# Eight more value products behind the Gram matrices, and low-rank products on 128 rows, in an RWKV-7 / GLA step on eight cores

## The chip, the cores and the metric

One Trainium2 chip, all eight of its cores. Each core computes its own slice of the tokens in one launch; the cores do not exchange anything. The metric is the device time in microseconds of the slowest core. Cores 0 to 3 are one die, 4 to 7 the other.

## The reference

One layer of a decoder with two mixers side by side, for a prompt of 1024 tokens and eight sample tokens, in fp32, followed by a SwiGLU block. Cut to what matters here:

```python
proj = xn @ lp['w_in']                       # r, k, v, w_lo, a_lo | q, k, v, g_lo, gates of GLA
r, k, v, w_lo, a_lo = split_cols(shifted, SHIFT_SIZES)      # shifted: mixed with the token before
w_log = -softplus(-(w0 + tanh(w_lo) @ w2)) - 0.5;  decay = exp(-exp(w_log))
a = sigmoid(a0 + a_lo @ a2)
kk = k * k_k, normalised per head of 64
# per token: S = S*w - (S kk) (a kk)^T + v k^T ;  o = S r
out = (sigmoid(gA) * norm(o) + sigmoid(gB) * gla) @ w_o;  h += out;  h += SwiGLU(norm(h))
```

`w2` and `a2` have 64 rows each: the products W (decay) and A (rate) contract over 64 channels.

## The kernel before

The model width of 1024 is worked in `NP` = 8 pairs of heads, 128 channels each. Tokens lie along the free axis, in three banks of 342, 342 and 341 columns (`XB`, `TB`); `KT` = 8 is the number of 128-row parts of a contraction over 1024. Keys and values of a pair are products of a weight split in a high and a low fp32r part with inputs split the same way (`wide`, `split_mm`): one step of one part is three matmuls of 342 columns. W, A and N (head sums of the squared key) are single plain fp32 products for each bank.

After the norm and the GLA heads (to 340 us of the span) the kernel goes through the pairs. For each pair `i` three things follow one another on TensorE:

* the **chunk loop** of pair `i-1` in `SLOTS` = 32 slots. In every second slot `chunk_step` multiplies the 64x64 states of the two heads by the chunk's map; VectorE adds the rest (line 1461) and gives the next state. Between the slots TensorE does products of pair `i` from the list `PRODUCTS`, spread by `slots()` over the 32 slots by their column cost. Slots are also program positions on ScalarE and VectorE: `first_phase(i, s)` places tanh, exponentials, scan, scaling and shift work relative to the slot in which a product ends (`ENDS`);
* the **Gram matrices** of pair `i` (`gram`, 64 small products), then, in `chunk_products`, the rest of the value products, transposes of values, queries and keys, scores, the merge gate, head sums of the pair before, and key products of the next pair;
* the products that invert the 64x64 blocks and make the chunk maps.

The list of a pair is K (24 steps), R (8), W, A, N (3 each), V (8 for each of the three banks). The first `HEAD` = 32 are done in the pair before. `SPREAD` = 57 less 32 are spread over the loop: W, A, N and the value steps of banks 0 and 1. The last `TAIL` = 8, the value steps of bank 2, stand after the loop: three ahead of the Gram matrices (in `chunk_products`, first line) and five behind. In pair 0 there is no loop; all of `SPREAD` is done in one go ahead of `chunk_products(0)`.

The other queues, in the order in which they matter around this place:

* **ScalarE**: tanh of W and A; the two exponentials of the decay sum after the scan (slot end of W + 5); rate `A` + 1; logarithm and exponential of the key lengths (end of N + 2); mixing of V.
* **GpSimd**: four elementwise operations in a row once the rates are there: lines 528, 533, 535 and 537 (the last writes the Gram keys KE). Later the low part of the next weights.
* **VectorE**: decay and scan (lines 1440, 1441, end of W + 2); scaling of K (1445, end of N + 10); AR0, the decayed K (1450, end of N + 12); BE, the update keys (1455, end of N + 14). The Gram matrices need AR0 and BE. Behind them: masks (1536), state part of the output, value shift (1342), score masks (1556), centring of the pair before (`centre`, 1485, waits for the head sums "mean" of TensorE), then `block_inverses` (from 1501), the dense inverses X (1575).
* **SP**: `relay`: the masked Gram matrices go to memory and come back as diagonal blocks (waited for by line 1501), the block inverses go out and come back (waited for by 1575).

TensorE waits for X (`x_dense`) ahead of the first inversion product. All of these are fixed by position; there is no other scheduler.

Of the kernel before, what the change touches and what calls it, by code (L numbers as in the profile page):

```python
# [22 lines left out]
P = 128  # L23
D = 1024
KT = D // P
# [45 lines left out]
P_CMUR, P_CMUK, P_CMUV, P_HW0, P_HA0, P_HKA, P_CKA = range(10, 17)  # L71
NPAR = 17

W_R, W_K, W_V, W_G, W_LORA, WP = 0, 1024, 2048, 3072, 4096, 4224
G_Q, G_K, G_V, G_B, WG = 0, 1024, 2048, 4096, 6144


# [43 lines left out]
           OWN_R + LOW_RANK + [("N", b, 0, 1) for b in FULL] + \  # L121
           [("V", b, kt, KT) for b in FULL for kt in range(KT)]
COST = {"W": 4 * 342, "A": 4 * 342, "N": 4 * 342, "K": 3 * 342, "V": 3 * 342, "R": 4 * RC}
TAIL = KT
HEAD = 4 * KT
SPREAD = len(PRODUCTS) - TAIL

# [10 lines left out]
def slots():  # L138
    whole = sum(COST[p[0]] for p in PRODUCTS[HEAD:SPREAD])
    out, spent = [-1] * HEAD, 0  # L140
    for p in PRODUCTS[HEAD:SPREAD]:
        out.append(spent * (SLOTS - 1) // whole)
        spent += COST[p[0]]
    return out + [SLOTS] * TAIL

# [15 lines left out]
def hybrid_step(nc, xT, xo, gains, consts, w_lo, w_glo, mu_lo, w_gla, w_gla2, glapar, w_pair, par,  # L161
                gla_s, wkv_s, w_o, w_gu, w_d, yT, shT, wkvp, glap, wkvs, glas):
    with ExitStack() as ctx:
# [36 lines left out]
        bank = [ctx.enter_context(nc.psum_tensor(f"bank{n}", [P, 512], F32)) for n in range(8)]  # L200
# [18 lines left out]
        WB = at(wb_at, WG)  # L219
        PAR = at(par_at, NP, NPAR)  # L220
        LO = at(lo_at, XC)
# [345 lines left out]
        def _(pe):  # L567
            def mm(out, lhsT, rhs, start, stop):
                return nc.tensor.matmul(out, lhsT, rhs, start=start, stop=stop)  # L569
# [28 lines left out]
            for kt in range(KT):  # L598
                pe.wait_ge(sq_ready, kt + 1)
                for b, (c0, n) in enumerate(TB):  # L600
                    last = mm(bank[b][:, 0:n], ONES, N_SQ[kt % 2][:, c0:c0 + n], kt == 0, kt == KT - 1)
# [18 lines left out]
            for h in range(GH):  # L620
# [8 lines left out]
                for kt in range(KT):  # L629
                    last = mm(bank[3][0:1, 0:DV], XO[:, kt, RC - 2:RC - 1],  # L630
                              WB[:, G_V + kt * DV:G_V + (kt + 1) * DV], kt == 0, kt == KT - 1)
                last.then_inc(g_vps, 1)
                pe.wait_ge(w_lo_ready, SPLIT["g V", h])
                for tt in range(NG):
# [3 lines left out]
                    for kt in range(KT):  # L638
# [4 lines left out]
                        last = mm(out, XH[:, kt, t], WVL[:, v], False, kt == KT - 1)  # L643
# [6 lines left out]
                for q in range(2):  # L650
# [9 lines left out]
                    for c in range(4):  # L660
                        cc = 4 * q + c
                        last = nc.tensor.transpose(bank[5][:, c * CG:(c + 1) * CG], GK_[:, cc * CG:(cc + 1) * CG], IDF)
# [17 lines left out]
                for vt in range(VT):  # L680
                    mm(bank[7][:, vt * CG:(vt + 1) * CG], VTM[:, c, vt * P:(vt + 1) * P], ATT, True, False)
                    last = mm(bank[7][:, vt * CG:(vt + 1) * CG], SP[c % 2][:, vt * P:(vt + 1) * P], GQ_[:, 0:CG],
                              False, True)
# [6 lines left out]
                for vt in range(VT):  # L690
                    last = mm(bank[6][:, vt:vt + 1], GS0[:, vt * P:(vt + 1) * P], GQ_[:, OWN:NO], True, True)
# [3 lines left out]
                for vt in range(VT):  # L695
                    last = mm(bank[2][:, 0:NO], ONES, GSQ[:, vt, :], vt == 0, vt == VT - 1)
                last.then_inc(done[2], 1)

            HALVES = [slice(64 * e, 64 * e + 64) for e in range(2)]

            def projection(i, m):
                job, b, kt, count = PRODUCTS[m]
                key = (job, i)
                if kt == 0 and b == 0 and job in "KV":
                    pe.wait_ge(pair_lo, 2 * i + 1 + "KV".index(job))
                if job == "W" and b == 0:
                    pe.wait_ge(pw["L"], i * 16 + 16)
                if job == "R" and kt == 0:
                    pe.wait_ge(pw["R"], i * 16 + 16)
                    if i:  # L710
                        pe.wait_ge(solved_ready, i * 2)
                if job == "N" and b == 0:
                    pe.wait_ge(ksq, i + 1)
                if job in "KV":
                    wide(key, b, kt, *((WKH, WKL) if job == "K" else (WVH, WVL)))
                elif job == "R":

                    last = mm(bank[b][:, 0:RC], WB[:, W_R + kt * P:W_R + kt * P + P], XO[:, kt, :], kt == 0, kt == KT - 1)
                    if kt == KT - 1:
                        last.then_inc(r_done, 1)  # L720
                else:
                    c0, n = TB[b]
                    pe.wait_ge(out_of[b], JOB[b, key] - 1)
                    if job == "N":
                        last = mm(bank[b][:, 0:n], BONES, EM[:, c0:c0 + n], True, True)
                    else:
                        r = HALVES["WA".index(job)]
                        last = mm(bank[b][:, 0:n], WB[r, W_LORA:W_LORA + 128], LO[r, c0:c0 + n], True, True)
                    last.then_inc(done[b], 1)

            def taken_after(i, what):
# [41 lines left out]
            def chunk_products(i):  # L773
# [80 lines left out]

                for last in gram((3, 4), BE):
                    last.then_inc(gram_done, 1)
                for m in range(3, KT):
                    projection(i, SPREAD + m)
                values_turned(0)
                queries_turned(0)  # L860
# [28 lines left out]
                for lv in range(len(LEVELS)):  # L889
                    for hf in range(2):  # L890
# [4 lines left out]
                        b = P_BANK[lv][hf]  # L895
                        for c in range(8):
                            for r in HALVES:
                                cc = 8 * hf + c
                                last = mm(bank[b][r, c * CR:(c + 1) * CR], GL[r, cc, :], X_[r, cc, :], True, True)
# [7 lines left out]
                    for hf in range(2):  # L907
# [6 lines left out]
                        for c in range(8):  # L914
                            for r in HALVES:
                                cc = 8 * hf + c
                                last = mm(bank[Y_BANK[lv][hf]][r, c * CR:(c + 1) * CR], PP[r, cc, :], Y[r, cc, :],
                                          True, True)
# [4 lines left out]
                for what in AFTER[:-1]:  # L923
# [9 lines left out]
                    for c in range(8):  # L933
                        cc = 8 * hf + c
                        for e, r in enumerate(HALVES):
                            out = bank[AFTER_BANK[what]][r, c * CR:(c + 1) * CR]
                            th, m = token_place(2 * c + hf, e)
                            if what[0] == "U":
                                last = mm(out, Y[r, cc, :], RH[r, cc, :], True, True)
                            elif what[0] == "H":  # L940
                                last = mm(out, Y[r, cc, :], AT[r, cc, :], True, True)
                            elif what[0] == "M":
                                last = mm(out, HS[th, m, :], BTT[th, m, :], True, True)
                            else:
                                mm(out, KTT[th, m, :], VTT[th, m, :], True, False)
                                last = mm(out, BTT[th, m, :], U[th, m, :], False, True)
# [3 lines left out]
                for q in range(OC):  # L950
                    for e, r in enumerate(HALVES):
                        th, m = token_place(C0 + q, e)
                        last = mm(bank[OWN_BANK[q]][r, 0:CR], HS[th, m, :], GT[th, e, :], True, True)
# [809 lines left out]
```

## Time and profile before

| | us |
|---|---|
| median of 3 runs | 1150.51 |
| lowest, highest | 1148.51, 1180.44 |
| the profiled execution | 1157.58 |
| its span, core 3, the slowest | 1155.8 |
| spans of the eight cores | 1136.8 to 1155.8 |
| TensorE busy | 1040.9 (90%) |
| VectorE busy | 472.4 (41%) |
| ScalarE busy | 322.0 (28%) |
| GpSimd busy | 142.7 (12%) |

The page gives busy times of one execution on its slowest core. A TensorE that is busy is not a TensorE at its full rate: its clock is granted at 1.2 or 2.4 GHz (0.50 or 1.00 in the views, or a mean over a stretch), and the ends of matmuls are modelled. In a list of instructions the first number is the start, the second the length, and square brackets give the idle time of that engine just before and what ended it; "issue" stands there where the profile shows no releaser. Nearly all TensorE work has the line of one helper, 569, so shapes and names tell the products apart: `64*128 64x342` is a W or A product, `x_high,wv_high` the first of the three matmuls of a value step, `64*64 64x64 x64` the Gram matrices or other per-chunk products.

### The profile page before, as it was taken

The page shows a single profiled execution, that of the slowest core. Times are in us where ns is not written, and L with a number is a line of the kernel's source. Part 1 is how long each engine was busy: PE and PEld are TensorE (multiplying, and loading weights), DVE is VectorE, ACT ScalarE, POOL GpSimd, SP SyncE. Part 2 cuts the span into 40 slices and gives each one's busy share as a digit, 9 for nine tenths or more (in the row PEclk, how much of TensorE's full clock was granted, in tenths as well). Part 3 has the DMA queues.
Part 4 walks back from the last instruction along what each step waited for, and adds up shares of the span by engine and source line. Part 5 has one row for each costly group of instructions (what it writes and reads, how often), then busy time and mean ns, then how long its engine had stood idle before and what let it go on. Part 6 is the DMA issues. An engine that isn't in the chain of part 4 may idle for free.

```text
span 1155.8 us, 27238 instructions; the slowest of 8 cores (1136.8 to 1155.8 us)
## 1 busy us (share of the span) xinstructions
PE 1040.9 (90%) x12400; PEld 906.0 (78%) x12400; DVE 472.4 (41%) x1044; ACT 322.0 (28%) x552; POOL 142.7 (12%) x84
## 2 busy tenths in 40 slices
PE   5599998989889999899998998999899958689997
PEld 3479696969779869868777787788698658589997
DVE  0730606051425456455544545465654553310001
ACT  4341414141235043143233331441331420110010
POOL 0000000000104121132032031121211310000000
PEclk9599898989878989889989899899889877599999
DMA  8040302120102112013022031111111046179742
GB/s 247 5 160 1 109 16 69 55 88 19 48 14 72 39 58 41 23 58 62 8 68 47 3 82 38 59 26 39 58 35 30 3 101 235 48 220 338 280 151 70
DMA packets 73620, 90.23 MB, mean 78 GB/s; under 512 B 54160, under 2 KB 56416, under 8 KB 71328
## 3 DMA queue, kind: packets, MB, share of 16 engines
q1 hardware_dynamic: 72416, 85.84, 24.4%
q0 software_dynamic: 1088, 2.64, 0.7%
q8 instruction: 98, 1.61, 0.6%
q14 instruction: 18, 0.15, 0.0%
HBM read 80.06 MB, written 8.40 MB: 77 GB/s over the span
## 4 chain that ended last, share of the span: by engine, by line
PE 76%; DVE 10%; issue 5%; ACT 4%; DMA 3%; SPq 1%; DVEq 0%; ACTq 0%
PE bank L569 74%; ACT phase L1025 2%; DMA gram_relay<-phase 1%; DMA phase<-gram_relay 1%; DVE phase L1450 1%; DVE x_low L1327 1%; ACT L1021 1%; DVE phase L1445 1%; DVE phase L1330 1%; PE bank L832 1%; DMA phase<-in_w_glo 1%; ACT wv_high L1032 1%; DVE phase L1461 1%; DVE phase L1342 1%; SPq L401 1%
## 5 line engine op out<-in xcount | busy, mean ns | idle before, releaser
L569 PEld LDWEIGHTS bank<-phase 64*64 64x64 f32 (+3 forms) x4504 | 184.1, 145 | 96.8 <-issue 43.8
L569 PE MATMUL bank<-phase 64*64 64x64 f32 (+3 forms) x4504 | 231.9, 240 | 30.7 <-DVE phase L1461 14.1
L569 PE MATMUL bank<-phase,kept 64*64 64x64 f32 (+2 forms) x2368 | 215.5, 267 | 13.5 <-ACT phase L1025 10.5
L569 PEld LDWEIGHTS bank<-phase,kept 64*64 64x64 f32 (+1 forms) x2368 | 183.8, 169 | 29.4 <-issue 7.5
L569 PE MATMUL bank<-kept 128*128 128x129 f32 (+5 forms) x816 | 159.2, 339 | 18.3 <-ACT phase L1025 8.6
L569 PEld LDWEIGHTS bank<-kept 128*128 128x128 f32 (+3 forms) x816 | 110.4, 196 | 50.4 <-issue 18.8
L569 PE MATMUL bank<-x_high,wk_high 128*128 128x342 f32 x312 | 110.2, 353 | 19.9 <-DVE x_low L1327 17.2
L569 PE MATMUL bank<-kept,phase 64*64 64x64 f32 (+2 forms) x2072 | 96.6, 236 | 22.0 <-issue 21.5
L1025 ACT ACTIVATE phase<-bank,kept 128x342 f32<-128x342 f32 (+2 forms) x120 | 61.9, 535 | 189.6 <-PE bank L569 188.1
L569 PEld LDWEIGHTS bank<-kept,phase 64*64 64x64 f32 (+2 forms) x2072 | 88.9, 150 | 26.1 <-issue 24.4
L569 PE MATMUL bank<-x_low,wk_high 128*128 128x342 f32 x312 | 103.5, 332 | 0.0
L569 PE MATMUL bank<-x_high,wk_low 128*128 128x342 f32 x312 | 103.3, 331 | 0.0
L1025 ACT ACTIVATE phase<-phase 128x1025 f32<-128x1025 f32 (+4 forms) x93 | 77.1, 836 | 76.2 <-DVE phase L1655 37.7
L1025 ACT ACTIVATE phase<-bank 128x512 f32<-128x512 f32 (+1 forms) x102 | 45.3, 478 | 146.6 <-PE bank L569 95.3
L569 PEld LDWEIGHTS bank<-x_high,wk_high 128*128 128x128 f32 x312 | 61.7, 198 | 27.5 <-DVE x_low L1327 10.8
L569 PE MATMUL bank<-x_high,wv_high 128*128 128x342 f32 x216 | 82.0, 380 | 0.0
L569 PE MATMUL bank<-wv_high,x_high 128*128 128x256 f32 x256 | 72.5, 283 | 2.2 <-ACT phase L1096 2.1
L569 PE MATMUL bank<-x_low,wv_high 128*128 128x342 f32 x216 | 72.7, 337 | 0.0
L569 PE MATMUL bank<-x_high,wv_low 128*128 128x342 f32 x216 | 72.1, 334 | 0.0
L569 PE MATMUL bank<-wv_high,x_low 128*128 128x256 f32 x256 | 71.9, 281 | 0.0
L569 PE MATMUL bank<-wv_low,x_high 128*128 128x256 f32 x256 | 71.7, 280 | 0.0
L1461 DVE SCALAR_TENSOR_TENSOR phase<-bank,phase 128x64 f32<-128x64 f32 x128 | 36.0, 281 | 77.3 <-PE bank L569 76.0
(150 smaller groups left out, 1231.0 us busy)
## 6 DMA issues: line engine op xcount, KB each, us to landing
kept<-in_w_gu SPq DMA_DIRECT2D x44, 512.0 KB, 16.7
kept<-in_w_pair SPq DMA_DIRECT2D x32, 512.0 KB, 4.8
kept<-in_w_d SPq DMA_DIRECT2D x8, 1408.0 KB, 9.1
kept<-in_w_gla SPq DMA_DIRECT2D x8, 1024.0 KB, 5.1
phase<-in_xT SPq DMA_DIRECT2D x8, 513.0 KB, 9.5
kept<-in_w_gla SPq DMA_DIRECT2D x8, 512.0 KB, 5.5
gram_relay<-phase SPq DMA_DIRECT2D x16, 256.0 KB, 3.9
kept<-in_w_o SPq DMA_DIRECT2D x8, 512.0 KB, 9.0
```

Of the source, the lines that this page charges most:

```text
L401: sp.dma_start(GPAR, glapar[:, :]).then_inc(par_loaded, 16)
L569: return nc.tensor.matmul(out, lhsT, rhs, start=start, stop=stop)
L832: last = nc.tensor.transpose(bank[TOKENS_BANK[m]][:, c * P:(c + 1) * P], src[:, (4 * (m % 2) + c) * P:(4 * (m % 2) + c + 1) * P], IDF)
L1021: nc.scalar.add_instruction(mybir.InstLoadActFuncSet(name=nc.get_next_instruction_name(), act_func_set_id=which, ins=[], outs=[]))
L1025: return nc.scalar.activation(out, in_, func, bias=bias, scale=scale)
L1032: nc.scalar.copy(dst[:, 0:n], src).then_inc(w_hi, 1)
L1327: V_.tensor_tensor(XL[:, kt, :], XR[:, kt, :], XH[:, kt, :].bitcast(F32), ALU.subtract).then_inc(x_lo, 1)
L1330: V_.scalar_tensor_tensor(XR[:, kt, 0:TS], XR[:, kt, 0:TS], GAINS[:, 0, kt:kt + 1], N_RS, ALU.mult, ALU.mult).then_inc(xn_ready, 1)
L1342: ins = V_.scalar_tensor_tensor(dst[:, c0:c0 + m], bank[b][:, 0:m], rest, t0[:, c0:c0 + m], ALU.mult, ALU.add)
L1445: V_.scalar_tensor_tensor(K, K, par1(P_KK), EM, ALU.mult, ALU.mult).then_inc(kk_ready, 1)
L1450: V_.tensor_tensor(AR0, K[:, 0:T].rearrange("p (c t) -> p c t", t=CR), EP[:, :, 0:CR], ALU.mult).then_inc(ar_ready, 1)
L1461: V_.scalar_tensor_tensor(SS[(c + 1) % 2], bank[3][:, 0:HD], DC[:, c:c + 1], NS[:, c, :], ALU.mult, ALU.add).then_inc(s_ready, 1)
```

## The change

`TAIL` becomes 16: the eight value steps of bank 1 leave the 32 slots and stand, with those of bank 2, after the loop, three steps ahead of the Gram matrices and thirteen behind. `SPREAD` becomes 49 and the 17 steps left (W, A, N, value bank 0) spread over all 32 slots: W in slots 0, 2, 4, A in 6, 8, 10, N in 12, 14, 16, value steps in 18 to 29 (before: W 0 to 2, A 4 to 7, N 8 to 11, values 13 to 30). All positions on ScalarE and VectorE that are counted from `ENDS` move with them; mixing and shift of value bank 1 go behind the loop (`first_phase(i, SLOTS + 1)`).

The low-rank weights are stored as two 128x128 blocks, W's with zeros in the lower 64 rows, A's with zeros in the upper ones, and the products contract over all 128 rows of `LO`. The transfer of these weights doubles from 64 to 128 KB, once a pair.

```diff
-W_R, W_K, W_V, W_G, W_LORA, WP = 0, 1024, 2048, 3072, 4096, 4224
+W_R, W_K, W_V, W_G, W_LORA, WP = 0, 1024, 2048, 3072, 4096, 4352
...
-TAIL = KT
+TAIL = 2 * KT
 HEAD = 4 * KT
 SPREAD = len(PRODUCTS) - TAIL
...
                     else:
-                        r = HALVES["WA".index(job)]
-                        last = mm(bank[b][:, 0:n], WB[r, W_LORA:W_LORA + 128], LO[r, c0:c0 + n], True, True)
+                        w = W_LORA + 128 * "WA".index(job)
+                        last = mm(bank[b][:, 0:n], WB[:, w:w + 128], LO[:, c0:c0 + n], True, True)
...
                 for last in gram((3, 4), BE):
                     last.then_inc(gram_done, 1)
-                for m in range(3, KT):
+                for m in range(3, TAIL):
                     projection(i, SPREAD + m)
...
+    def low_rank(w2, a2, c0):
+        both = np.zeros((P, 2 * 128), np.float32)
+        both[0:64, 0:128], both[64:128, 128:256] = w2[:, c0:c0 + 128], a2[:, c0:c0 + 128]
+        return both
...
-                                            np.concatenate([a["rwkv_w2"][0][:, i * 128:i * 128 + 128],
-                                                            a["rwkv_a2"][0][:, i * 128:i * 128 + 128]], 0)], 1)
+                                            low_rank(a["rwkv_w2"][0], a["rwkv_a2"][0], i * 128)], 1)
```

## Rows read from the trace of the kernel before

**Rows 1.** The page: span, TensorE's busy time, and its granted clock in 40 slices.
```profile
span 1155.8 us, 27238 instructions; the slowest of 8 cores (1136.8 to 1155.8 us)
...
PE 1040.9 (90%) x12400; PEld 906.0 (78%) x12400; DVE 472.4 (41%) x1044; ACT 322.0 (28%) x552; POOL 142.7 (12%) x84
...
PEclk9599898989878989889989899899889877599999
```

**Rows 2.** Stretches of core 3: busy by engine, clock, DMA share, GB/s.
```profile
412.00:415.00 3.00, 2.74 (x18) 1.54 (x17) 1.60 (x7) 2.20 (x4) 0.00 (x0) 1.00 0.02 5
415.00:424.00 9.00, 9.00 (x26) 4.10 (x24) 5.59 (x11) 5.07 (x7) 1.41 (x2) 0.50 0.36 112
424.00:439.00 15.00, 14.66 (x125) 11.87 (x125) 8.06 (x18) 4.99 (x9) 7.44 (x4) 0.96 0.11 43
```

**Rows 3.** TensorE of core 3 in time order, pair 1.
```profile
414.96 2.58 PE L569 MATMUL bank<-kept 64*128 64x342 f32 x4
...
439.34 1.16 PE L569 MATMUL bank<-phase 64*64 64x64 f32 x64
...
442.89 0.60 PE L796 MATMUL bank<-kept,phase 128*128 128x128 f32 x4
...
448.54 0.39 PE L569 MATMUL bank<-kept 128*128 128x129 f32 x2
...
467.06 3.21 PE L569 MATMUL bank<-kept,phase 64*64 64x64 f32 x55 [3.11 <-issue]
```

**Rows 4.** TensorE of core 1, the last loop that carries products (pair 7).
```profile
888.32 1.42 PE L569 MATMUL bank<-kept 64*128 64x342 f32 x4
...
912.70 1.16 PE L569 MATMUL bank<-phase 64*64 64x64 f32 x64
```

**Rows 5.** VectorE of core 3 in time order, pair 1.
```profile
412.43 0.28 DVE L1461 SCALAR_TENSOR_TENSOR phase<-bank,phase 128x64 f32<-128x64 f32 x1
...
416.24 2.29 DVE L1441 TENSOR_TENSOR_SCAN phase<-kept,phase 128x1024 f32<-128x1024 f32 x1
...
430.38 1.55 DVE L1445 SCALAR_TENSOR_TENSOR phase<-phase,kept 128x1025 f32<-128x1025 f32 x1
...
433.85 1.21 DVE L1455 SCALAR_TENSOR_TENSOR phase<-phase 128x1025 f32<-128x1025 f32 x1
...
449.04 0.29 DVE L1485 SCALAR_TENSOR_TENSOR kept<-bank,kept 128x129 f32<-128x129 f32 x1 [2.52 <-PE bank L569]
449.76 1.07 DVE L1501 TENSOR_TENSOR phase<-kept,phase 128x128 f32<-128x128 f32 x1 [0.42 <-DMA phase<-gram_relay]
```

**Rows 6.** VectorE of core 1: first state update of the same loop.
```profile
885.80 0.28 DVE L1461 SCALAR_TENSOR_TENSOR phase<-bank,phase 128x64 f32<-128x64 f32 x1
```

**Rows 7.** ScalarE of core 3, pair 1: the two exponentials of the decay sum.
```profile
418.56 2.15 ACT L1025 ACTIVATE phase<-phase 128x1024 f32<-128x1024 f32 x2 [0.44 <-DVE phase L1441]
```

**Rows 8.** GpSimd of core 3, pair 1: first and last of its four operations.
```profile
422.42 1.20 POOL L528 TENSOR_SCALAR phase<-phase,kept 128x1025 f32<-128x1025 f32 x1 [31.59 <-ACT phase L1025]
...
428.46 2.39 POOL L537 TENSOR_TENSOR kept<-phase 128x1024 f32<-128x1024 f32 x1
```

**Rows 9.** VectorE of core 3, pair 0: scaling of K and AR0.
```profile
353.21 2.77 DVE L1445 SCALAR_TENSOR_TENSOR phase<-phase,kept 128x1025 f32<-128x1025 f32 x1 [3.58 <-ACT phase L1025]
...
356.38 2.94 DVE L1450 TENSOR_TENSOR phase<-phase 128x1024 f32<-128x1024 f32 x1
```

**Rows 10.** GpSimd of core 3, pair 0: its third and fourth operation.
```profile
352.50 2.38 POOL L535 TENSOR_TENSOR phase<-phase 128x1024 f32<-128x1024 f32 x1
354.84 3.39 POOL L537 TENSOR_TENSOR kept<-phase 128x1024 f32<-128x1024 f32 x1
```

**Rows 11.** TensorE of core 1: the Gram matrices of pair 0.
```profile
364.43 1.87 PE L569 MATMUL bank<-phase 64*64 64x64 f32 x59 [3.13 <-DVE phase L1455]
```

**Rows 12.** Stretches of core 1 around and behind them.
```profile
364.00:366.00 2.00, 1.57 (x59) 1.57 (x62) 1.15 (x4) 0.00 (x0) 0.00 (x0) 0.57 0.00 0
...
368.00:370.00 2.00, 2.00 (x16) 1.98 (x16) 0.28 (x5) 0.40 (x1) 0.00 (x0) 1.00 0.43 67
```

## The prediction

> **What bounds the kernel now.** I read the page's totals first: TensorE is busy 90% of a 1155.8 us span, and the line of granted clock goes up and down between 8 and 9 tenths through the pairs [rows 1]. So the question is twofold: where does TensorE wait, and where does it work at half clock? The profiled core is the slowest of spans from 1136.8 us on [rows 1]. The stretches of pair 1's chunk loop show the clock: 1.00, then 0.50 for 9 us, then 0.96, and TensorE is busy all through the 0.50 [rows 2]. What runs there are the W and A products on 64 rows: four instructions (two products) take 2.58 us in it [rows 3], and 1.42 us on core 1 at full clock [rows 4]. So this is not idleness: the clock fell from 2.4 to 1.2 GHz behind four us of 64-row products, while 128-row work in the same kernel runs on at 1.00.
>
> Then I measured each pair in three legs. **L**: from the first state update of the loop to the Gram matrices, 412.43 to 439.34, 26.9 us. **B**: from there to the first product on the dense block inverses, to 467.06, 27.7 us. **C**: from there to the next loop's first state update, 24.1 us in most pairs and about 25.6 where the clock dips once [rows 3, 5]. L is 26.9 in five of core 3's seven loops (29.9 and 31.3 in the others), and on core 1's last loop it is 26.9 too (885.80 to 912.70) although the A products there ran at full clock [rows 4, 6]. A loop that takes the same time with and without the half clock is not bound by TensorE throughout. The chain in it is another one: VectorE's scan starts 3.8 us after the first state update, ScalarE's two exponentials at 6.1, GpSimd's four operations run from 10.0 to 18.4, and VectorE's scaling of K at 18.0 holds the port until 19.5 [rows 5, 7, 8]; only the last 7.4 us are TensorE's products.
>
> In B, TensorE stands 3.11 us before the block inverses; core 3 has such a wait in all eight pairs, 1.3 to 5.8 us, 21.5 us together. The block inversion starts at 449.76, when the relay has landed, but VectorE does the centring of the pair before (449.04, 0.29 us) ahead of it, and that waits for TensorE's head sums at 448.54 [rows 3, 5]. So the relay ends last by 0.4 us only; over the seven pairs its lead is 0.3 to 3.4 us, 1.2 on average.
>
> **The change, part by part.**
>
> Moved work. Eight value steps (24 matmuls) leave the loop for the place behind the Gram matrices; five of them there take 442.89 less 440.50, 0.49 us each [rows 3], so B gets 3.9 us more of TensorE. They issue no DMA. What they are moved past: value turning, query turning, scores, key turning and the head sums, all on TensorE. Of those the head sums count. They come 3.9 us later, centring ends 10.0 + 3.9 = 13.9 us after the Gram start instead of 10.0, and the inversion starts then instead of at 10.4 [rows 5]. From there to TensorE's product it was 17.3 us in pair 1 (467.06 less 449.76) and 16.0 on average over the seven. B becomes 13.9 + 16.0 = 29.9, against 190.4 / 7 = 27.2: **+18.9 us over seven pairs**. The moved work thus does not fill the wait; it pushes the wait ahead of itself. Pair 0 has no centring: there the steps were hidden before (TensorE waited for VectorE at the Gram start in any case), they cost 3.9 and remove its wait of 2.2: **+1.7**.
>
> The spreading. With 49 products ahead of the tail the W, A and N steps stand two slots apart and the first value part ends in slot 29. Scaling of K, its decayed form AR0 and the update keys BE are tied to the last N: they go from slots 21, 23, 25 to 26, 28, 30, right ahead of the Gram matrices, which wait for them. Working through pair 1's loop, from its first state update: the third W step comes one chunk step later, the scan starts at 4.3 instead of 3.8 (TensorE then stands some 2 us, as step 5 needs the update queued behind the 2.29 us scan), GpSimd starts at 10.5 and its third operation ends at 16.6. TensorE reaches slot 26 at 16. Scaling of K is then held by GpSimd. Pair 0 shows this very meeting: the scaling begun at 353.21 ends only 1.1 us after GpSimd's next operation is issued at 354.84, that one takes 3.39 instead of 2.39 us, and AR0 at 356.38 lasts 2.94 us, until it is through [rows 8 to 10]. So: K done at 17.7, GpSimd's fourth operation at 20.1, AR0 at 21.2, state update and value shift 0.8, BE 1.2 [rows 5]: 23.2, Gram start at **23.3**. Bounds: 21.0 if nothing is held, 24.3 if the W steps still run at 1.2 GHz. Core 3's seven L were 195.7 and become 163.1: **-32.6**; without its two long loops the gain is 25.2.
>
> The Trainium skill's page "SBUF — State Buffer", section "SBUF: two separate sides", calls this port pair an exclusive lock for a whole instruction. The rows of pair 0 agree; by a shared bandwidth instead, the sum would be 2.3 us a pair lower.
>
> The padding. Full-rate W and A products cost what 64 rows cost (1.42 us for two), and the weight transfer doubles to 128 KB, a loop ahead of its use: nothing. What it removes, 9 us of half clock, was 4.5 us of TensorE time a pair, but the chain above ends later than TensorE in either case, so it is already in the 23.3 and not an item of its own.
>
> Clock around the Gram matrices. In the new loop TensorE has three value steps after step 15 and then stands some 3.3 us for BE. Core 1's pair 0 is the nearest row: after 3.13 us of standing the clock is 0.57 in the stretch behind [rows 11, 12]; a dip of some 3.4 us costs 1.7. The four cores that stood about 3 us at this place all dipped, so I take 1.3 a pair of a range from 0 to 3.4: **+9.1**. On the other side, core 3's C has a dip of 1.5 us in pairs 0, 1, 3, 4 and 6, each behind its wait for the block inverses, and none in pairs 2 and 5, whose waits were the shortest. The waits of 0, 3 and 6 become as short: three dips go, **-4.5**.
>
> Sum for core 3: -32.6 + 18.9 + 1.7 + 9.1 - 4.5 = -7.4, a span of 1148 and 1150 for the profiled execution (its own time 1157.58 lies 1.8 above its span). For a core with L at 26.9 throughout and few dips in C the same terms give -25.2 + 18.9 + 1.7 + 9.1 - 1.5, 3 us more. The median of the runs, 1150.51, is 0.6% below the profiled execution and has fewer of core 3's long loops and dips; I take half of core 3's gain, 4 us: **1146.5 us**.
>
> **The rivals.**
> Faster: VectorE and GpSimd don't hold each other up. Then the Gram start is at 21.0, TensorE stands only a little and keeps its clock: 7 x 2.3 + 9.1 = 25 less, 1121.5. For it: on core 3 the scaling in pair 1 lost only 0.5 us [rows 5]; against it: in pair 0, where the operations meet as they will now, both were held [rows 9, 10]. 0.16.
> Slower: the clock stays at 1.2 GHz from the wait for BE through all 13 value steps. They take 6.4 us longer instead of 1.3: 7 x 5.1 = 36, 1182. For it: 0.50 held for 9 us in [rows 2]; against it: it did so under 64-row work, and behind core 1's wait it was back at 1.00 by 368 us, 3.6 us after the Gram start. It decides from 3.9 us a pair on. 0.12.
> The padding changes nothing: the clock falls in the W and A steps as before. The scan then starts 1 us later: Gram start 24.3, 7 us more, 1153.5. The Trainium skill's page "TensorE: Matmul & The Clock Gate", section "What's actually happening", has the clock follow how busy TensorE is; by that alone these steps, busy throughout, would not have lost it, and rows wouldn't matter. The fall in a busy stretch [rows 2] speaks against that as the whole rule. 0.15.
>
> **How the numbers follow.** The forecast has 0.57, with a range of its own from 1137 to 1156 (dip 0 to 3.4 us a pair, inversion start 0.5 us either way). Two per cent, about what a measurement of this kernel can tell from no change, is 1127.5 to 1173.5. The faster case lies outside that below, the slower above, the two others within: faster 0.16, same 0.72, slower 0.12. The range 1127 to 1162 takes in the forecast, the case without effect of the padding and the edge of the faster one.
>
> **What the profile would show.** Granted clock at 1.00 in the W and A steps; L near 23.3, with TensorE idle for VectorE's BE ahead of the Gram matrices; AR0 near 2.9 us instead of 1.2; centring 13.6 us behind the Gram start, the inversion right behind it without waiting for the relay; B near 30 and still a wait of 1 to 3 us ahead of the block inverses. The prediction is wrong if L falls to 21 or less, if the inversion does not follow the head sums, or if the clock is at 0.50 for most of the 13 value steps.

## The result, and the profile after

The changed kernel takes 1164.8 us (median; 1162.5 to 1166.7) against 1151.1 for the kernel before beside it: a ratio of 1.0131 [1.0093, 1.0168]. That is 1.3% slower, inside the 2% but above the range of 1127 to 1162, and on the other side of 1150.5 than the forecast of 1146.5. The profiled execution took 1166.19 us. In some executions of the runs below one die is slower at a lower clock; ratios are of the others alone, and where too few were left there is no ratio and the profile is used. The mean span of the eight cores is given beside the times. For the changed kernel it is 1157.6 us here and 1162.6 us on another chip, so a difference of less than 5 us in it, between runs on different chips, says nothing by itself.

The page of after, its lines as in [rows 1]:

```profile
span 1164.3 us, 27238 instructions; the slowest of 8 cores (1143.9 to 1164.3 us)
...
PE 1030.5 (89%) x12400; PEld 901.3 (77%) x12400; DVE 477.0 (41%) x1044; ACT 323.2 (28%) x552; POOL 142.4 (12%) x84
...
PEclk9599898989887989999979989899899777599999
```

TensorE is busy 10 us less than before and the span is 8.5 us longer, so the time went into waiting, or into work that others wait for. The spans and clocks of all cores, mean 1157.6 us against 1143.5 before:

```profile
core 0: 1143.9 us, clock 0.922
core 1: 1153.1 us, clock 0.908
core 2: 1163.0 us, clock 0.896
...
core 4: 1164.3 us, clock 0.901
core 5: 1162.9 us, clock 0.901
```

The longest cores have the lowest clock. The three legs of the prediction, as means over the seven pairs of all eight cores (each read from the time lists of TensorE and VectorE; "half clock" is the time at 0.50 within L, from the clock record):

```
                                       before   after   forecast
L, first state update to Gram            27.4    25.6    23.3
   of it at half clock                    9.0     9.9     none
B, Gram to block inverses, pairs 1-7     26.5    30.2    29.9 + 1.3 (dip)
   inversion starts after Gram           10.9    14.1    13.9, later by the dip
B of pair 0                              27.4    30.9    +1.7
C, to the next loop                      24.5    24.3    shorter by dips
```

7 x (-1.80 + 3.70 - 0.23) + 3.5 = +15.2 us, against +14.1 measured on the mean span. L fell by 1.8 us instead of 4.1, and it is not one number: it runs from 23.0 to 29.4. In the 14 of 56 loops that keep their clock L is 23.0; 10 us of half clock go with 25.2, 17 with 28.1, 21 with 29.4.

One loop of each kind shows where the clock goes. Core 0, clock kept. First VectorE, then TensorE, in time order:

```profile
492.26 0.28 DVE L1461 SCALAR_TENSOR_TENSOR phase<-bank,phase 128x64 f32<-128x64 f32 x1
...
496.72 2.29 DVE L1441 TENSOR_TENSOR_SCAN phase<-kept,phase 128x1024 f32<-128x1024 f32 x1
...
508.57 1.50 DVE L1445 SCALAR_TENSOR_TENSOR phase<-phase,kept 128x1025 f32<-128x1025 f32 x1
...
510.19 3.20 DVE L1450 TENSOR_TENSOR phase<-phase 128x1024 f32<-128x1024 f32 x1
```

```profile
499.56 0.33 PE L569 MATMUL bank<-phase 64*64 64x64 f32 x4 [2.22 <-DVE phase L1461]
...
500.85 0.84 PE L569 MATMUL bank<-phase,kept 128*128 128x342 f32 x2
...
515.25 1.59 PE L569 MATMUL bank<-phase 64*64 64x64 f32 x64 [2.28 <-DVE phase L1455]
```

From 492.26 to 515.25, 23.0 us. AR0 is held to 3.20 us, since GpSimd's fourth operation runs at the same time:

```profile
508.94 3.36 POOL L537 TENSOR_TENSOR kept<-phase 128x1024 f32<-128x1024 f32 x1
```

Core 5, clock lost, TensorE in time order, the same pair:

```profile
505.49 0.33 PE L569 MATMUL bank<-phase 64*64 64x64 f32 x4 [2.22 <-DVE phase L1461]
...
506.94 1.51 PE L569 MATMUL bank<-phase,kept 128*128 128x342 f32 x2
...
526.31 1.16 PE L569 MATMUL bank<-phase 64*64 64x64 f32 x64 [0.16 <-DVE phase L1455]
...
539.24 0.39 PE L569 MATMUL bank<-kept 128*128 128x129 f32 x2
...
555.79 2.08 PE L569 MATMUL bank<-kept,phase 64*64 64x64 f32 x64 [1.15 <-issue]
```

and its stretches, columns as in [rows 2]:

```profile
498.00:506.00 8.00, 5.16 (x33) 2.88 (x34) 5.77 (x16) 4.71 (x7) 0.00 (x0) 1.00 0.00 0
506.00:524.00 18.00, 18.00 (x90) 11.59 (x91) 6.40 (x15) 6.02 (x8) 8.20 (x4) 0.53 0.29 96
524.00:526.00 2.00, 2.00 (x25) 1.80 (x22) 1.74 (x3) 1.00 (x5) 0.59 (x1) 1.00 0.02 7
```

Both cores have the same wait of 2.22 us for the state update queued behind the scan. On core 5 the first N product behind it (two instructions of 128x342) takes 1.51 us instead of core 0's 0.84: the granted clock is at 0.50. It stays there through the rest of the thinned loop, though TensorE is busy 18.00 of 18 us. The loop now lasts 28.1 us (498.20 to 526.31), bound by TensorE: before the Gram matrices it waits only 0.16 us, not 2.28. In [rows 2] the fall came in the W and A steps; now it comes a few steps later, behind the wait for the scan. That wait is not wholly new. In the kernel before, 19 of 56 loops kept their clock through W and A, then had a wait of 1.64 us for the scan and 3.4 us of half clock behind it. In the changed kernel the wait is 2.22 us in every loop, and 42 of 56 loops lose the clock there, 38 of them for 10 us or more.

VectorE of core 5 around its relay, to be held against [rows 5]:

```profile
539.74 0.29 DVE L1485 SCALAR_TENSOR_TENSOR kept<-bank,kept 128x129 f32<-128x129 f32 x1 [2.52 <-PE bank L569]
539.95 1.57 DVE L1501 TENSOR_TENSOR phase<-kept,phase 128x128 f32<-128x128 f32 x1
```

The centring ends 13.7 us behind the Gram start, and the inversion follows at once, with no DMA to wait for ([rows 5] had 0.42 us of it). TensorE still stands 1.15 us at 555.79.

### The profile page after: what moved, and what is told of

Same layout as the page of the kernel before. It is cut to its first block, busy times and chain, and to the rows that moved or that the text cites. A ratio compares the mean times of both kernels' runs of the same rounds, so it can differ in the third digit from the quotient of the medians.

```text
span 1164.3 us, 27238 instructions; the slowest of 8 cores (1143.9 to 1164.3 us)
## 1 busy us (share of the span) xinstructions
PE 1030.5 (89%) x12400; PEld 901.3 (77%) x12400; DVE 477.0 (41%) x1044; ACT 323.2 (28%) x552; POOL 142.4 (12%) x84
## 3 DMA queue, kind: packets, MB, share of 16 engines
q1 hardware_dynamic: 72416, 86.36, 25.4%
## 4 chain that ended last, share of the span: by engine, by line
PE 46%; DVE 5%; issue 3%; ACT 0%; DVEq 0%
PE bank L569 44%; PE bank L832 1%; DVE phase L1461 1%; DVE phase L1455 1%; PE bank L808 1%; PE bank L796 0%; DVE phase L1611 0%; DVE phase L1445 0%; DVE phase L1450 0%; DVE phase L1440 0%; DVE phase L1342 0%; DVE phase L1646 0%; DVE phase L1658 0%; ACT phase L1025 0%; DVE phase L1617 0%
## 5 line engine op out<-in xcount | busy, mean ns | idle before, releaser
L569 PE MATMUL bank<-kept 128*128 128x129 f32 (+5 forms) x816 | 153.0, 329 | 14.1 <-ACT phase L1025 6.3
L569 PEld LDWEIGHTS bank<-kept 128*128 128x128 f32 (+2 forms) x816 | 107.0, 192 | 45.8 <-issue 24.2
L569 PE MATMUL bank<-kept,phase 64*64 64x64 f32 (+2 forms) x2072 | 93.0, 230 | 16.9 <-issue 16.4
L569 PEld LDWEIGHTS bank<-kept,phase 64*64 64x64 f32 (+2 forms) x2072 | 85.5, 145 | 21.0 <-issue 19.3
L569 PE MATMUL bank<-x_high,wv_low 128*128 128x342 f32 x216 | 74.8, 346 | 0.0
## 6 DMA issues: line engine op xcount, KB each, us to landing
kept<-in_w_gu SPq DMA_DIRECT2D x44, 512.0 KB, 20.5
```

## The experiments

The theory after this reading (**clock**): the 2.2 us wait takes the clock, the thin work behind it doesn't bring it back, and a loop without half clock is 23.0 us. Its rivals: L is long for another reason and the clock merely goes with it (**chain**); the pushed centring is all there is to it (**centring**). Edits are against the changed kernel; line numbers below an inserted edit move by a few.

**One part at a time.** Padding alone:

```diff
-TAIL = 2 * KT
+TAIL = KT
```

> The kernel before with only the low-rank products padded to 128 rows; the value steps stay in the loop. Theory 1 (64-row products lower the clock in the old loop, and in the new one it is the wait for the scan and the thinner loop that do): the W and A products run at 1.00, what is left is at most a short dip behind the scan; the loop from its first state update to the Gram matrices stays at 26.9 us where the rates and GpSimd set its middle, the two or three longer loops of a core (28 to 31 us) get rarer; 1140 to 1151 us. Rival (the number of rows does not matter to the clock): W and A stretch at 0.50 for some 9 us in most pairs as before, 1151 us.

Measured 1158.7 us, ratio 1.003 [1.0002, 1.0057]. The half clock per loop falls from 9.0 to 4.9 us, and L stays (27.6 against 27.4): what TensorE gains the chain doesn't take, as argued. Loops without any half clock are 26.1 us. The mean span is 1145.6 against 1143.5. What is left of the half clock comes behind waits now, for the scan (1.77 us) and for the scaling of K.

The move alone, with the 64-row weights, their products and their 64 KB transfer as before:

```diff
-                        w = W_LORA + 128 * "WA".index(job)
-                        last = mm(bank[b][:, 0:n], WB[:, w:w + 128], LO[:, c0:c0 + n], True, True)
+                        r = HALVES["WA".index(job)]
+                        last = mm(bank[b][:, 0:n], WB[r, W_LORA:W_LORA + 128], LO[r, c0:c0 + n], True, True)
```

> The changed kernel with the low-rank products on 64 rows again; the value steps are moved. Theory 1 (the slower time comes from the half clock in the thinned loop, whatever set it off): the clock falls in the W and A steps already and stays down for 10 to 17 us in most loops, loops of 26 to 29 us, 1162 to 1172 us, not faster than the changed kernel. Rival (the padding is what costs): 1145 to 1152 us. Leg from the Gram matrices to the block inverses 30 us in either case.

Measured 1187.9 us, ratio 1.0294 [1.0255, 1.0332]. The half clock begins in the W and A steps as before the change, and now lasts some 20 us a loop. Core 0, pair 2's loop:

```profile
496.00:500.00 4.00, 3.26 (x15) 2.03 (x16) 1.83 (x9) 2.22 (x3) 0.00 (x0) 0.69 0.00 0
500.00:504.00 4.00, 4.00 (x14) 1.57 (x12) 2.50 (x4) 1.09 (x2) 0.00 (x0) 0.50 0.00 0
504.00:522.00 18.00, 17.39 (x99) 10.40 (x99) 7.43 (x19) 7.58 (x9) 8.19 (x4) 0.61 0.27 92
```

So padding is worth next to nothing in the old arrangement (ratio 1.003, if anything a loss) and some 20 us in the new one (ratio 1.0294 without it, 1.0131 with it; mean span 1179.2 against 1157.6). One part's value depends on the other: without the eight steps in the loop TensorE is what binds it as soon as the clock is halved (in the loops that lose it TensorE waits 0.14 us ahead of the Gram matrices in e2, 0.17 in the changed kernel, and 2.29 where the clock is kept).

**Centring.** It is issued from ahead of the block inversion to behind its first loop, so that the inversion doesn't queue behind the head sums:

```diff
+                if i:
+                    centre(i - 1)
...
-                if i:
-                    centre(i - 1)
```

> The changed kernel, with the centring of the pair before moved on VectorE from ahead of the block inversion to behind its elimination steps, so that the inversion need not wait for TensorE's head sums. Theory (the moved steps push the wait for the block inverses ahead of themselves through that centring): the inversion starts when the relay lands, 10.4 to 11.8 us behind the Gram start instead of 13.7; TensorE's own work then ends last, the leg is 28.6 to 29 us instead of 30.1 and the waits ahead of the block inverses are under 1 us; 7 x 1.3 = 9 us less than the changed kernel, about 1155. Rival (the relay lands late anyway, or ScalarE's norm work, now later, holds the scored values up): leg at 30 us, 1164.

Measured 1156.4 us, 1.0009 [0.9993, 1.0026]: with a mean span of 1149.3 it is 8.3 us below the changed kernel. The inversion starts 11.4 us behind the Gram start instead of 14.1, and B is 29.1 instead of 30.2; L has 25.4, nearly as in the changed kernel. TensorE's Gram matrices and VectorE's inversion of core 0, pair 2, 10.9 us apart, with the centring now behind:

```profile
522.81 1.16 PE L569 MATMUL bank<-phase 64*64 64x64 f32 x64 [0.15 <-DVE phase L1455]
```

```profile
533.71 0.38 DVE L1501 TENSOR_TENSOR phase<-kept,phase 128x128 f32<-128x128 f32 x1
...
538.75 0.29 DVE L1485 SCALAR_TENSOR_TENSOR kept<-bank,kept 128x129 f32<-128x129 f32 x1
```

The centring was the cause of the late inversion, and only 1.1 of its 2.6 us come through a pair. It explains next to nothing of L.

**The wait.** Twelve matmuls whose result nobody reads are put in slot 8, where TensorE stands for the scan:

```diff
+                    if i < NP and s == 8:
+                        for _ in range(12):
+                            mm(bank[4][:, 0:342], XH[:, 0, 0:P], XH[:, 0, 0:342], True, True)
```

> The changed kernel, with twelve matmuls that compute nothing (128 rows, 342 columns, into a bank that is free there) behind the second A step, where TensorE otherwise stands 2.2 us for the state update behind the scan. They take 12 x 0.157 = 1.9 us, so nothing is later while the clock is at 2.4 GHz. Theory 1 (this wait sets the clock down, and the thin loop behind it keeps it down): the granted clock stays at 1.00 through N and the value steps, loops at 23.4 to 23.9 us instead of 25.8 on average, 7 x 2.2 = 15 us less: 1145 to 1151 us. Rival (the clock falls from the sparse work of the loop as a whole): stretches of 10 to 17 us at 0.50 stay, and with them 1160 to 1170 us.

The profile: half clock 9.9 to 0.0 us a loop, L 23.0 instead of 25.6, mean span 1146.8. B goes from 30.2 to 31.1, since a dip now falls behind the wait at the Gram matrices in nearly every pair (inversion at 15.0 instead of 14.1). The times spread too far for a ratio (median 1169.3, lowest 1160.9). The same kernel on another chip:

> The filling of the wait for the scan alone, once more, beside the changed kernel on the same chip: loops of 23.2 us, leg to the block inverses 30.9 us; 7 x (2.6 - 0.9) = 12 us less than the changed kernel in the same batch, 1150 to 1156 us. Rival (the gain of the loops in the profile does not reach the time): no difference.

Measured 1153.4 us, 0.9982 [0.9953, 1.0011]; L 23.0 in all 56 loops, half clock 0.0, B 31.2, mean span 1145.0: added work takes 12.6 us off the changed kernel, and 17.6 off the changed kernel on the same chip (e8 below). TensorE of core 0, in time order, then its stretch behind the place:

```profile
496.80 2.31 PE L569 MATMUL bank<-x_high 128*128 128x342 f32 x12
499.44 0.33 PE L569 MATMUL bank<-phase 64*64 64x64 f32 x4 [0.33 <-DVE phase L1464]
```

```profile
500.00:510.00 10.00, 10.00 (x82) 6.43 (x81) 5.11 (x14) 5.96 (x6) 7.04 (x4) 1.00 0.55 173
```

The chunk step behind the scan starts 7.3 us after the loop's first state update (492.15), as without them on core 0 above (492.26 to 499.56); what differs is the clock of what follows. Here the dip at the Gram matrices can be read by itself. Core 0, the same pair:

```profile
515.14 1.77 PE L569 MATMUL bank<-phase 64*64 64x64 f32 x64 [2.29 <-DVE phase L1458]
```

```profile
516.00:518.00 2.00, 2.00 (x40) 1.88 (x33) 0.99 (x2) 0.00 (x0) 0.00 (x0) 0.50 0.04 8
518.00:520.00 2.00, 2.00 (x12) 2.00 (x11) 1.32 (x8) 0.00 (x0) 0.00 (x0) 0.78 0.19 30
520.00:522.00 2.00, 2.00 (x15) 2.00 (x14) 0.57 (x1) 0.55 (x1) 0.00 (x0) 1.00 1.00 173
```

In 50 of the 56 pairs the clock falls behind this wait of 2.3 us, each time for 3.4 us; the inversion then starts at 15.2 us instead of 13.7, so one dip costs 1.5 us.

As a control the same twelve go elsewhere, into slot 20:

```diff
+                    if i < NP and s == 20:
+                        for _ in range(12):
+                            mm(bank[4][:, 0:342], XH[:, 0, 0:P], XH[:, 0, 0:342], True, True)
```

> Control for the filling: the same twelve idle-time matmuls in slot 20, where TensorE does not wait. Theory 1 (the wait for the scan sets the clock down): the long stretches at 0.50 stay in about half of the loops or more, the fillings cost 1.9 us there at full clock and more at half, hidden only where AR0 or BE end the loop; loops of 25 to 28 us, not faster than the changed kernel. Rival (any extra work in the loop keeps the clock): loops of 23.5 us, 15 us less.

Measured 1167.3 us, 1.0102 [1.0040, 1.0165]; L 26.0, half clock 7.1, mean span 1158.2. TensorE of core 0 and the stretches around:

```profile
503.72 0.33 PE L569 MATMUL bank<-phase 64*64 64x64 f32 x4 [2.22 <-DVE phase L1464]
```

```profile
500.00:504.00 4.00, 1.78 (x13) 0.70 (x11) 3.74 (x6) 1.90 (x4) 0.00 (x0) 1.00 0.00 0
504.00:522.00 18.00, 18.00 (x116) 12.25 (x115) 6.79 (x17) 6.93 (x10) 8.20 (x4) 0.72 0.28 96
```

The wait and the half clock behind it are back; with 7.1 us it is somewhat shorter than the 9.9 of the changed kernel. It is the place that counts, not the added work.

Then both waits are filled, the one at the Gram matrices with fourteen:

```diff
+                for _ in range(14 if i else 0):
+                    mm(bank[4][:, 0:342], XH[:, 0, 0:P], XH[:, 0, 0:342], True, True)
```

> The changed kernel with twelve idle-time matmuls behind the second A step and fourteen (2.2 us) ahead of the Gram matrices, where TensorE otherwise stands 2.3 to 2.9 us for BE. Theory: what the first filling won in the loop was partly given back, since the clock then fell in the wait for BE and the Gram matrices and head sums came 0.9 us later; with both waits filled the loops stay at 23.0 to 23.4 us and the inversion starts at 13.7 us behind the Gram start instead of 14.8: leg to the block inverses 30.0 us; about 6 us less than with the first filling alone, 12 to 20 us less than the changed kernel. Rival: the clock falls there in any case, because what stands around it is light; no difference to the first filling alone.

Measured 1145.9 us, 0.9916 [0.9887, 0.9946]: L 23.0 in all 56 loops, no half clock in any of them, B 29.6, mean span 1135.0. Against the changed kernel that is 22.6 us of mean span, of which 7 x 2.65 = 18.6 are L and 7 x 0.58 = 4.1 are B. Core 0:

```profile
492.00:500.00 8.00, 6.86 (x46) 4.63 (x45) 5.85 (x15) 4.65 (x7) 0.00 (x0) 1.00 0.01 2
500.00:515.00 15.00, 15.00 (x125) 11.15 (x123) 10.03 (x18) 7.23 (x12) 9.82 (x5) 1.00 0.34 116
```

**The wait made smaller instead.** Three tries. The W, A and N steps back to the slots they had before, with the eight value steps still moved:

```diff
-    whole = sum(COST[p[0]] for p in PRODUCTS[HEAD:SPREAD])
+    whole = sum(COST[p[0]] for p in PRODUCTS[HEAD:SPREAD + KT])
```

> The changed kernel, with W, A, N and the first value part in the slots that they have in the kernel before (W 0 to 2, A 4 to 7, N 8 to 11, values 13 to 21) and nothing in slots 22 to 30. Moved value steps and padding stay. Theory 1 (the spreading is what makes the loop slow, by its wait for the scan and its thin second half): the wait for the scan is 1.6 us and dips stay possible behind it, but the value steps are dense; BE is ready by 22 us and three bare chunk steps follow: loops of 23.5 to 25 us, 1150 to 1160 us. Rival (moved work alone costs it): 1164 us.

Missed: L is 27.4, not 23.5 to 25; 1193.2 us, 1.0262 [1.0133, 1.0392], mean span 1168.8. The added 1.8 us a loop over the changed kernel's L are 12 us, about the whole of the difference in mean span. Its stretches on core 0, and TensorE's first value step of this loop:

```profile
586.00:588.00 2.00, 2.00 (x8) 0.85 (x9) 0.51 (x1) 0.88 (x1) 1.01 (x1) 0.61 0.96 383
588.00:596.00 8.00, 6.28 (x52) 4.80 (x50) 4.16 (x7) 3.96 (x4) 7.21 (x4) 1.00 0.03 8
596.00:600.00 4.00, 0.95 (x10) 0.63 (x12) 3.80 (x7) 0.00 (x0) 0.00 (x0) 0.72 0.00 0
600.00:606.00 6.00, 6.00 (x107) 5.44 (x108) 1.02 (x5) 0.49 (x4) 0.59 (x1) 0.62 0.03 8
```

```profile
588.17 0.42 PE L569 MATMUL bank<-x_high,wv_high 128*128 128x342 f32 x1
```

The clock falls twice: behind a 1.77 us wait for the scan, to be back at 1.00 by 588, and again behind a 2.44 us wait for the scaling of K, which GpSimd holds to 2.87 us. Behind the second there are only bare chunk steps. So old slots are no remedy: they bring the scaling back into the middle of the loop, with nothing behind it to fill. The first fall lasts 3.4 us in 37 of the 42 loops that have one. That the value steps end it is not shown: in this loop it ended ahead of the first of them, under N products that stand closer together than in the changed kernel, and the wait ahead of it is shorter too.

The rate's products (the three A steps) packed into consecutive slots:

```diff
+    out[HEAD + 3:HEAD + 6] = [6, 7, 8]
```

> The changed kernel, with the three A steps in slots 6, 7 and 8 instead of 6, 8 and 10; nothing else moves. Theory 1 (TensorE's 2.2 us wait for the state update behind the scan sets the clock down, and it then stays down): the wait shrinks to about 0.6 us, and the rates are ready ahead of the exponentials, so GpSimd's third operation ends some 3 us earlier and AR0 is no longer held; loops of 21.5 to 23.5 us without the dips of 10 to 17 us; 1135 to 1150 us. Rival (the clock falls because the loop holds too little work, wait or no wait): long stretches at 0.50 stay, loops of 25 to 28 us, 1158 to 1165 us.

Measured 1163.3 us, 1.0080 [1.0050, 1.0110]; half clock 11.1 a loop, L 25.2. The wait wasn't removed, only cut in two, so the run doesn't tell the theories apart:

```profile
505.99 0.33 PE L570 MATMUL bank<-phase 64*64 64x64 f32 x4 [1.65 <-DVE phase L1462]
506.71 0.33 PE L570 MATMUL bank<-phase 64*64 64x64 f32 x4 [0.39 <-DVE phase L1462]
```

It showed something else: its three loops without half clock are 20.5 us, not 23.0. The rates are ready earlier, so GpSimd starts 7.5 us behind the first state update instead of 10.6 and is through before AR0, which is then not held. Over its eight uses on core 0, in this run, then in the changed kernel's cores 0 and 5 (line, tiles, count, busy us, mean ns):

```profile
L1451 DVE TENSOR_TENSOR phase<-phase 128x1024 f32<-128x1024 f32 x8 | 11.8, 1470 | 0.0
```

```profile
L1450 DVE TENSOR_TENSOR phase<-phase 128x1024 f32<-128x1024 f32 x8 | 21.7, 2711 | 0.0
```

```profile
L1450 DVE TENSOR_TENSOR phase<-phase 128x1024 f32<-128x1024 f32 x8 | 13.8, 1719 | 0.0
```

In the changed kernel AR0 takes 3.20 us in each of the 14 loops that keep their clock, and 1.22 us in the 42 that lose it: there TensorE comes to that slot after GpSimd is done.

The scan cut in halves in two slots:

```diff
-                    V_.tensor_tensor_scan(B, CON[:, C_RR:C_RR + T], B, 0.0, ALU.mult, ALU.add).then_inc(ldr, 1)
+                    V_.tensor_tensor_scan(B[:, 0:T // 2], CON[:, C_RR:C_RR + T // 2], B[:, 0:T // 2], 0.0, ALU.mult, ALU.add)
+                if s == ENDS["W", 2] + 4:
+                    V_.tensor_tensor_scan(B[:, T // 2:T], CON[:, C_RR:C_RR + T // 2], B[:, T // 2:T], 0.0, ALU.mult, ALU.add
+                                          ).then_inc(ldr, 1)
```

> The changed kernel, with VectorE's scan of the decays in two halves of 512 tokens, in slots 6 and 8, with a state update between them. TensorE's wait of 2.2 us becomes one of about 1.1 and one of about 0.2; the end of the chain through ScalarE and GpSimd is 0.3 us later. Theory 1: the shorter wait sets the clock down in fewer loops, half clock per loop falls from 10 us to under 5, loops of 24.0 to 25.0 us on average, 1150 to 1158 us. Rival: as in the changed kernel, 1162 to 1168 us.

Half clock 3.0 us a loop, L 23.9; the wait is now 1.16 us and 42 of 56 loops keep their clock. This is between the changed kernel and the filled one, as the clock theory has it. The mean span is 1155.5; the times, 1179.3 us and 1.0175 [1.0045, 1.0305], are too wide to tell more.

**The changed kernel again**, as a measure of how far the legs repeat on another chip:

> The changed kernel itself, unaltered, on the same chip as the three runs beside it, so that they can be compared: 1162 to 1168 us, loops of 25.8 us on average with 10 us of half clock in each.

L 25.8, half clock 10.5, B 30.3 (25.6, 9.9, 30.2 the first time), mean span 1162.6. The times spread too far for a ratio: median 1192.6, lowest 1170.5.

**All three causes at once**: the centring behind the inversion's first loop (as above), the rate's products packed, ten fillers in slot 8.

> The changed kernel with three edits together: A steps in slots 6, 7, 8, ten filling matmuls behind the last of them, and the centring behind the elimination steps of the block inversion. Theory 1: loops of 20.6 us where the clock holds (four such loops were seen with the A steps packed), leg to the block inverses 28.9 us: 7 x (20.6 + 28.9) against 7 x (27.45 + 26.5) before, 31 us less than the kernel before, 1120 us; if the clock falls in a third of the loops, 1130. Rival (the loop loses its clock in any case): loops of 25 us, 1151 us.

Measured 1126.6 us, 0.9745 [0.9655, 0.9835]: 2.5% faster than the kernel before, with an interval from 1.6 to 3.5%, and a mean span of 1110.7 us against 1143.5. L 20.7, half clock 0.0, B 28.8. Core 0, one whole loop:

```profile
482.00:490.00 8.00, 7.15 (x46) 4.68 (x46) 5.69 (x14) 5.68 (x9) 0.52 (x1) 1.00 0.15 40
490.00:502.00 12.00, 12.00 (x106) 8.63 (x107) 7.47 (x17) 5.81 (x10) 8.29 (x5) 1.00 0.32 118
```

From e10 to this: 7 x (2.28 + 0.83) = 21.8 of 24.3 us in mean span. The packed rates took 0.4 us off L without fillers (e5); with the clock kept L is 2.28 us shorter than in e10, and the centring, as e4 shows, does next to nothing for L.

## Why the prediction was wrong

For an average core, the prediction's own terms give 7 x (23.3 - 27.4) + 7 x (29.9 - 26.5) + 1.7 + 9.1 - 3 = about +3 us; the measured terms give +15. Point by point:

- **The spreading, L 23.3.** This is the step that failed, by 2.3 us a pair, +16. Its schedule was right: TensorE stands 2.22 us where "some 2 us" was written, AR0 is held to 3.20 us (2.9 forecast), and the loops that keep their clock last 23.0. What it left out is what those 2 us do to the clock. The wait was costed at its own length and as hidden behind the chain. But it leaves the loop at 1.2 GHz for 9.9 us on average, and the thinned loop has no more slack to hide that in. Fillers at that place (e7, e12, e10) take the half clock and 2.65 us of L away, the same fillers elsewhere (e11) don't: this is shown. The chain rival falls with them, as the chain was left as it was. That it is the thin work that keeps the clock down is argued, by two waits of nearly the same length: behind the 2.3 us at the Gram matrices, where value steps follow without a break, every fall in e12 lasts 3.4 us; behind the 2.22 us in the thinned loop 38 of 42 last 10 us or more. No run changed the density alone.
- **Core 3 for all cores.** The forecast of -4 us is half of core 3's gain, and core 3 was not the average: its B was 27.2 us where the mean of the eight cores was 26.5, and it had two long loops (29.9 and, read from the trace again, 30.9 instead of 31.3). The terms on means give the +3 above, 7 us more than the forecast. This is a second miss, and the trace of the kernel before had the numbers for it.
- **The bound of 24.3.** It covered W steps at 1.2 GHz, a cause already seen, and no loop bound by TensorE. With 10 to 21 us of half clock L is 25.2 to 29.4, so the range's upper end was too low too.
- **The slower rival.** It had the right kind of mechanism, a clock that stays low behind a wait, and the wrong wait: the one for BE at the Gram matrices, where the value steps follow, instead of the one for the scan. Its evidence against ("back at 1.00 by 368 us" in [rows 12]) holds for its own place. Nothing was weighed for the other place.
- **The padding, nothing.** Half right. In the old loop it halves the half clock and buys no time (e1). In the moved loop it is worth some 20 us (e2), and "not an item of its own" was true only as long as the chain stays the later one. W and A at 1.00 was right up to the wait: there is no half clock in the first 5 us of any loop.
- **The Gram dip, 1.3 a pair.** Right where its condition holds, and the condition mostly fails. TensorE stands 2.29 us there (3.3 forecast) and dips only in the 14 loops that keep their clock; the others wait 0.17 us. So it costs 0.4 us a pair in the changed kernel, 0.9 less than forecast. With the clock kept (e12) the inversion is later by 1.35 us on average (15.0 against 13.7), and filling the wait (e10) gives that back. So one miss partly covers the other.
- **The moved steps, B 29.9.** Right, by the mechanism given: in the 42 pairs without a dip the inversion starts at 13.7, behind the head sums, and B is 29.8. The moved steps don't fill the wait for the block inverses, which is still 2.1 us (2.3 before). e4 shows the centring to be what carries the delay.
- **Pair 0**, +1.7 forecast, +3.5 measured: TensorE is at half clock there for 6.3 us instead of 1.8 (means of eight cores), which had no term. **C**: shorter by 0.2 us a pair, 1.6 in all; the forecast's dips that go were 1.5 to 4.5.
- **VectorE and GpSimd hold each other.** Right where the clock is kept; [rows 9] and [rows 10] are what core 0 shows at 508 us (3.20 and 3.36 us). The Trainium skill's page "SBUF — State Buffer", section "SBUF: two separate sides", has an exclusive lock for such a pair. The trace agrees, and so does e5, where AR0 is down to 1.22 us in every loop as soon as GpSimd is ahead.

The rest of the sum holds once the clock is kept in the loop: the mean span of e12, with its dip at the Gram matrices, is 1.5 us above the kernel before, where the terms give about 3. That e10 takes 1145.9 us, close to the forecast of 1146.5, is luck: it also lacks the dip of 9 us at the Gram matrices, which the forecast had added.

## What to carry to other kernels

Cost a wait of TensorE twice: by its length, and by the clock of the work behind it, and ask whether the stage behind it has slack to hide that. Read the terms of a forecast from the mean of all cores, not from the slowest one. When work is taken out of a loop to fill a gap elsewhere, the loop grows gaps of its own: look for the longest operation of the engine that TensorE follows there (here a 2.29 us scan) and leave dense work, or idle matmuls, in its place. And before filling a wait, look for what is queued ahead of its cause: here an operation of 0.29 us carried the whole delay of the moved work to the block inversion.

## What the runs showed of the hardware that was not expected

- A wait of 2.2 us can leave TensorE at 1.2 GHz for 10 to 20 us of uninterrupted work: on core 5 it was busy 18.00 of 18 us at a mean of 0.53. The same wait on core 0 at 499.56 cost nothing, so the outcome isn't certain in a single loop; over 56 loops the mean is 9.9 us in one run and 10.5 in another. The Trainium skill's page "TensorE: Matmul & The Clock Gate", section "Why this matters for your kernels", advises against idle gaps between bursts of matmuls, since the clock falls behind them; the gaps it names are longer than this one, and here the measurement decides. Filling the wait in e12 gave 2.65 us a loop for a gap that cost nothing by its own length.
- TensorE can lose the clock while it is busy, and stay without it. The 64-row products lost it in [rows 2] and in 37 of the 56 loops of the kernel before; with the eight value steps gone the loop then stays at half clock for some 20 us (e2). With the rows padded by zeros no loop loses it in the first 5 us.
- TensorE is 89% busy, and needless matmuls still pay, by where they stand: on one chip twelve a loop gave 1167.3 us in slot 20 and 1153.4 in the wait for the scan, and twenty-six in both waits 1145.9.
